# Packing small TensorE products into full or paired array tiles in a mixer, RWKV and attention kernel

## The diff under test

1. The high and low halves of the mLSTM gate rows (GRS) and of the attention decay (frs) are put on different partitions of one tile (rows 0 and 32; rows 0 and 64), with zeros between, and the selecting matrices sel4 and sel8 get a second copy on those partitions. One product over 36 or 72 rows takes the place of two over 4 or 8. GpSimd builds the taller matrices with one more select each; VectorE clears the two tiles.
2. The values of the attention are made for two heads at a time, after the odd head, with the products of the two heads alternating between the halves of the output partitions.
3. The RWKV state holds only the two 64x64 diagonal blocks of a pair. Its update takes two 64-column products in place of one of 128 columns, its uses take 64-row products, and VectorE's update of it is one operation on 256 columns in place of four on 128 with a mask.
4. In VectorE's order, the copies of the query and key items 3 to 7 move behind parts of the gate rows: item 3 behind the first direction, item 4 behind the second, items 5 to 7 behind the signal m_ready.

```diff
@@ -152,8 +152,8 @@
-        sel4 = at("sel4", [MH, MH, P], F32R, M0 + 8448)
-        sel8 = at("sel8", [FH, FH, P], F32R, M0 + 10496)
+        sel4 = at("sel4", [32 + MH, MH, P], F32R, M0 + 8448)
+        sel8 = at("sel8", [64 + FH, FH, P], F32R, M0 + 10496)
@@ -168,7 +168,7 @@
         SM = at("SM", [P, 2, 2, S], F32, A0 + 45120)
         GR = at("GR", [MH, 4, S], F32, A0 + 49216)
-        GRS = at("GRS", [MH, 4, S], F32R, A0 + 49216)
+        GRS = at("GRS", [32 + MH, 2, S], F32R, A0 + 49216)
         GA = at("GA", [MH, 8, S], F32, A0 + 53312)
         AT = at("AT", [P, 8, MH], F32, A0 + 61504)
@@ -199,7 +199,7 @@
         fp = at("fp", [P, 2, 384], F32, A0 + 36864)
         fr = at("fr", [FH, 3, S], F32, C0 + 4160)
-        frs = at("frs", [FH, 2, 384], F32R, M0 + 6400)
+        frs = at("frs", [64 + FH, 384], F32R, M0 + 6400)
         lora = at("lora", [P, 2, 512], F32, A0 + 24576)
         BK = at("BK", [P, NPAIR, NCH, 2, CH_T], F32, A0 + 40960)
...
@@ -387,7 +387,8 @@
             nc.gpsimd.memset(eps_c[:, 1:2], GN_EPS).then_inc(sem("consts_ready"), 1)
             link(nc.gpsimd.memset(plain(sel4[:, :, :]), 1.0))
-            keep(sel4[:, :, :], [[-1, MH], [0, P]], 0, 1, ALU.is_equal)
+            keep(sel4[0:32, :, :], [[-1, MH], [0, P]], 0, 1, ALU.is_equal)
+            keep(sel4[32:32 + MH, :, :], [[-1, MH], [0, P]], 0, 1, ALU.is_equal)
             link(nc.gpsimd.memset(mask_m[:, :, :, :], 1.0))
             for sb in range(NT):
@@ -407,7 +408,8 @@
 
             link(nc.gpsimd.memset(plain(sel8[:, :, :]), 1.0))
-            keep(sel8[:, :, :], [[-1, FH], [0, P]], 0, 1, ALU.is_equal)
+            keep(sel8[0:64, :, :], [[-1, FH], [0, P]], 0, 1, ALU.is_equal)
+            keep(sel8[64:64 + FH, :, :], [[-1, FH], [0, P]], 0, 1, ALU.is_equal)
 
             link(nc.gpsimd.memset(mask_f[:, :], 0.0))
@@ -744,8 +746,8 @@
             A(fr[:, 1, :], fr[:, 1, :], ACT.Ln, bias=eps_c[0:FH, 0:1]).then_inc(sem("log_act"), 1)
             act.wait_ge(sem("fr_ready"), 2)
-            A(frs[:, 0, 0:P], fr[:, 1, 0:P], ACT.Copy, scale=-float(FD) ** 0.5)
-            A(frs[:, 0, P:384], fr[:, 1, :], ACT.Copy, scale=-float(FD) ** 0.5).then_inc(sem("log_act"), 1)
+            A(frs[0:FH, 0:P], fr[:, 1, 0:P], ACT.Copy, scale=-float(FD) ** 0.5)
+            A(frs[0:FH, P:384], fr[:, 1, :], ACT.Copy, scale=-float(FD) ** 0.5).then_inc(sem("log_act"), 1)
             feed(FIRST["fox_v"] + 3)
 
@@ -767,7 +769,7 @@
                 act.wait_ge(sem("fpt_mm"), h + 1)
                 if h >= 2:
-                    act.wait_ge(sem("fo_mm"), h - 1)
+                    act.wait_ge(sem("fo_mm"), h // 2)
                 nc.scalar.copy(fpt[:, h % 2, :], PS[:, 4, 0:384]).then_inc(sem("fpt_ready"), 1)
 
@@ -787,7 +789,7 @@
             def yf_high(half):
 
-                act.wait_ge(sem("fo_mm"), 4 * half + 4)
+                act.wait_ge(sem("fo_mm"), 2 * half + 2)
                 nc.scalar.copy(YFH[:, 2 * half:2 * half + 2, :].rearrange("p c s -> p (c s)"), PS[:, 5, :]).then_inc(
                     sem("yfh_ready"), 1)
@@ -1205,10 +1207,7 @@
                     wait("at_ready_m", 1)
                 wait("w_ready", 2 * h - 2)
-                for part_ in range(2):
-                    last = mm(PS[:, 6 + h % 2, :], sel4[:, h, :], GRS[:, 2 * part_:2 * part_ + 2, :], start=part_ == 0,
-                              stop=part_ == 1)
-                last.then_inc(sem("mb_mm"), 1)
+                mm(PS[:, 6 + h % 2, :], sel4[:, h, :], GRS[:, :, :], start=True, stop=True).then_inc(sem("mb_mm"), 1)
 
             def numerators(e):
@@ -1331,7 +1330,7 @@
                     q = 2 * half + c
                     for h2 in range(2):
-                        last = mm(PS[64 * h2:64 * h2 + 64, 7, c * S:(c + 1) * S], plain(sel8[:, 2 * q + h2, 0:64]), rn8[:, :],
+                        last = mm(PS[64 * h2:64 * h2 + 64, 7, c * S:(c + 1) * S], plain(sel8[0:FH, 2 * q + h2, 0:64]), rn8[:, :],
                                   start=True, stop=True)
                 last.then_inc(sem("norm_mm"), 1)
@@ -1416,10 +1415,8 @@
                     mm(dst, fqk[b:b + 64, h // 2, t * P:(t + 1) * P], fqk[b:b + 64, 4 + h // 2, 0:n], start=(t == 0),
                        stop=False, skip_group_check=True)
-                for part_ in range(2):
-                    last = mm(PS[:, score_bank(h), 0:384], sel8[:, h, :], frs[:, part_, :], start=False,
-                              stop=part_ == 1, skip_group_check=True)
-                last.then_inc(sem("fs_mm"), 1)
+                mm(PS[:, score_bank(h), 0:384], sel8[:, h, :], frs[:, :], start=False, stop=True,
+                   skip_group_check=True).then_inc(sem("fs_mm"), 1)
 
             def f_transposes(h):
@@ -1428,17 +1425,18 @@
                 last.then_inc(sem("fpt_mm"), 1)
 
-            def f_values(h):
-                wait("fpt_ready", h + 1)
-                if h == 4:
+            def f_values(c):
+                wait("fpt_ready", 2 * c + 2)
+                if c == 2:
                     wait("yfl_ready", 1)
-                b = 64 * (h % 2)
                 for t in range(NT):
                     for sb in range(t + 1):
                         k = 0 if t == 0 else 1 + sb
-                        last = mm(PS[b:b + 64, 5, (h // 2 % 2) * S + t * P:(h // 2 % 2) * S + (t + 1) * P],
-                                  fv[:, sb, h * FD:(h + 1) * FD], fpt[:, h % 2, k * P:(k + 1) * P], start=(sb == 0),
-                                  stop=(sb == t))
+                        for h2 in range(2):
+                            h = 2 * c + h2
+                            last = mm(PS[64 * h2:64 * h2 + 64, 5, (c % 2) * S + t * P:(c % 2) * S + (t + 1) * P],
+                                      fv[:, sb, h * FD:(h + 1) * FD], fpt[:, h2, k * P:(k + 1) * P], start=(sb == 0),
+                                      stop=(sb == t))
                 last.then_inc(sem("fo_mm"), 1)
 
@@ -1481,7 +1479,7 @@
                         dst = PS[rows, 0, q * 64:(q + 1) * 64]
                         if c:
-                            mm(dst, CR[:, q, c, 0, :], S2[:, q, rows], start=True, stop=True)
+                            mm(dst, CR[rows, q, c, 0, :], S2[rows, q, :], start=True, stop=True)
                         last = mm(dst, PK[:, c, h2, q, 0:64], UV[:, c, q, rows], start=(c == 0), stop=True,
                                   skip_group_check=True)
@@ -1502,12 +1500,17 @@
                 if c < NCH - 1:
                     for q in range(NPAIR):
-                        last = mm(PS[:, 2, q * P:(q + 1) * P], BKT[:, c, q, :], UV[:, c, q, :], start=True, stop=True)
+                        for h2 in range(2):
+                            rows = slice(64 * h2, 64 * h2 + 64)
+                            last = mm(PS[rows, 2, q * 64:(q + 1) * 64], BKT[:, c, q, rows], UV[:, c, q, rows], start=True,
+                                      stop=True)
                     last.then_inc(sem("su_mm"), 1)
                 if c:
                     for q in range(NPAIR):
-                        mm(PS[:, 1, q * 64:(q + 1) * 64], S2[:, q, :], CR[:, q, c, 1, :], start=(q == 0), stop=True,
-                           skip_group_check=True)
+                        for h2 in range(2):
+                            rows = slice(64 * h2, 64 * h2 + 64)
+                            mm(PS[rows, 1, q * 64:(q + 1) * 64], S2[rows, q, :], CR[rows, q, c, 1, :], start=(q == 0),
+                               stop=True, skip_group_check=True)
                 for q in range(NPAIR):
                     for h2 in range(2):
@@ -1529,7 +1532,8 @@
                     solve(h // 2)
                 gate_part(24 + h)
-                f_values(h)
+                if h % 2:
+                    f_values(h // 2)
 
             def fox_item(c):
@@ -1751,6 +1755,7 @@
 
 
+            V.memset(plain(GRS[:, :, :]), 0.0)
             link(V.memset(ST[:, 127:128], 1.0))
             V.memset(v1[:, :, :, MDV:MDV + 1], 1.0)
@@ -1780,8 +1785,7 @@
             V.tensor_scalar(ST[:, 48:48 + RW_CHUNKS], vec[:, mu:mu + RW_CHUNKS], -1.0, 1.0, ALU.mult, ALU.add)
             V.tensor_scalar(ST[:, 100:104], vec[:, ka:ka + 4], -1.0, 1.0, ALU.mult, ALU.add)
-            for m in range(2, 6):
-                qk_copy(m)
+            qk_copy(2)
             wait("log_act", 3)
             for d in range(2):
@@ -1794,11 +1798,13 @@
                 link(V.tensor_tensor_scan(GA[:, 6 + d, order], GA[:, 4 + d, order], GA[:, 4 + d, order], 0.0, ALU.max,
                                           ALU.bypass))
-                qk_copy(6 + d)
+                qk_copy(3 + d)
             V.tensor_tensor(GA[:, 0:2, :], GA[:, 2:4, :], GA[:, 6:8, :], ALU.add)
-            link(V.tensor_copy(GRS[:, 0:2, :], GA[:, 6:8, :]))
-            V.tensor_tensor(GRS[:, 2:4, :], GA[:, 6:8, :], plain(GRS[:, 0:2, :]), ALU.subtract).then_inc(
+            link(V.tensor_copy(GRS[0:MH, :, :], GA[:, 6:8, :]))
```

(18 more changed lines are left out.)

## The program it belongs to

```python
# mLSTM: decay weights of a head need a row statistic of every token
m_t = jnp.maximum(log_inter, jnp.max(log_d, axis=-1))
d = jnp.exp(log_d - m_t[..., None])
...
# forgetting attention, per head
s = jnp.einsum('bhqd,bhkd->bhqk', q[:, :, q0:q1], k[:, :, :q1]).astype(jnp.float32) * scale
s = s + c[:, :, q0:q1, None] - c[:, :, None, :q1]
...
outs.append(jnp.einsum('bhqk,bhkd->bhqd', p, v[:, :, :q1]))
...
# RWKV-7 state, 64 x 64 per head
sa = jnp.einsum('bhij,bhj->bhi', state, -kk_t)
state = (state * w_t[:, :, None, :] + sa[..., None] * (kk_t * a_t)[:, :, None, :]
         + v_t[..., None] * k_t[:, :, None, :])
return state, jnp.einsum('bhij,bhj->bhi', state, r_t)
```

## The kernel as it stood

| | before |
|---|---|
| median of 3 runs | 1435.0 us (1434.68 to 1435.93) |
| the profiled execution's own time | 1435.93 us |
| its span in the profile | 1434.2 us |
| PE busy | 1397.6 us (97%) |
| DVE busy | 918.1 us (64%) |
| ACT busy | 872.0 us (61%) |
| POOL busy | 776.4 us (54%) |
| chain that ended last | PE 56%, POOL 20%, issue 14%, DVE 5% |
| granted TensorE clock, mean | 0.994 |

### One profiled run, no edit

The page is one execution under the profiler, slowest core; times in us unless marked ns, Lnnn a source line. Parts: engine busy times, 40 slices in busy tenths (PEclk is TensorE's granted clock), DMA queues, the critical chain, the costliest instruction groups (busy, mean ns, idle before and its releaser), DMA issues.

```text
span 1434.2 us, 28612 instructions
## 1 busy us (share of the span) xinstructions
PE 1397.6 (97%) x9434; PEld 1224.0 (85%) x9434; DVE 918.1 (64%) x1965; ACT 872.0 (61%) x1496; POOL 776.4 (54%) x348
## 2 busy tenths in 40 slices
PE   8999999999999999899999999999999999999997
PEld 7778888888887777689999999999998888888886
DVE  3774882215754644535999369999977776555555
ACT  5475774447656646556666768888874444444443
POOL 6966899876755514777999976776740000000000
PEclk9999999999999999999999999999999999999999
DMA  6634556545444312654555655665658767655652
GB/s 209 205 112 133 191 200 198 189 163 175 150 136 131 117 45 74 209 187 162 178 187 166 195 174 186 188 202 190 197 182 322 272 237 235 209 186 192 188 191 95
DMA packets 75352, 256.63 MB, mean 179 GB/s; under 512 B 8472, under 2 KB 8856, under 8 KB 75032
## 3 DMA queue, kind: packets, MB, share of 16 engines
q1 hardware_dynamic: 64192, 231.76, 49.5%
q10 hardware_dynamic: 11096, 24.00, 4.6%
HBM read 244.72 MB, written 11.01 MB: 178 GB/s over the span
## 4 chain that ended last, share of the span: by engine, by line
PE 56%; POOL 20%; issue 14%; DVE 5%; ACT 2%; DMA 2%; POOLq 0%; ACTq 0%; DVEq 0%; SPq 0%
PE PS L1077 49%; POOL WL L402 19%; PE PS L1638 2%; PE PS L1460 1%; DMA RAW<-weights 1%; DMA stage<-gates_rest 1%; PE PS L1417 0%; PE PS L1439 0%; DVE GA L1795 0%; ACT WH L460 0%; PE PS L1364 0%; DVE H L1985 0%; DVE GA L1794 0%; DMA fbias<-fox_bias 0%; DVE BK L1999 0%
## 5 line engine op out<-in xcount | busy, mean ns | idle before, releaser
L402 POOL TENSOR_TENSOR WL<-RAW,WH 128x1024 fp32r<-128x1024 f32 x306 | 754.5, 2478 | 278.4 <-ACT WH L460 197.7
L1077 PE MATMUL PS<-XHL,WH 128*128 128x256 f32 x2528 | 462.1, 284 | 4.5 <-POOL WL L402 1.8
L951 ACT CAST WH<-RAW 128x1024 fp32r<-128x1024 f32 x252 | 264.4, 1049 | 246.3 <-PE PS L1077 225.2
L1077 PEld LDWEIGHTS PS<-XHL,WH 128*128 128x128 f32 x2528 | 393.7, 192 | 11.2 <-issue 7.9
L1077 PE MATMUL PS<-XHL,WL 128*128 128x256 f32 x1264 | 357.5, 283 | 0.0
L460 ACT CAST WH<-RAW 128x1024 fp32r<-128x1024 f32 x184 | 191.2, 1047 | 109.3 <-PE PS L1077 96.2
L1077 PEld LDWEIGHTS PS<-XHL,WL 128*128 128x128 f32 x1264 | 242.3, 192 | 0.0
L2428 DVE TENSOR_TENSOR WL<-RAW,WH 128x1024 fp32r<-128x1024 f32 x128 | 156.8, 1225 | 126.3 <-ACT WH L951 126.2
L1077 PE MATMUL PS<-WH,CL 128*128 128x512 f32 x512 | 202.5, 396 | 0.0
L1077 PE MATMUL PS<-WL,CH 128*128 128x512 f32 x512 | 200.4, 391 | 0.0
L1077 PE MATMUL PS<-WH,CH 128*128 128x512 f32 x512 | 199.3, 389 | 0.0
(11 more groups left out here) (405 smaller groups left out, 1998.2 us busy)
## 6 DMA issues: line engine op xcount, KB each, us to landing
RAW<-weights SPq DMA_DIRECT2D x438, 512.0 KB, 3.7
gates_rest<-stage ACTq DMA_DIRECT2D x32, 272.0 KB, 4.6
stage<-gates_rest ACTq DMA_DIRECT2D x32, 272.0 KB, 4.2
H<-x SPq DMA_DIRECT2D x2, 512.0 KB, 4.6
LG<-rows ACTq DMA_DIRECT2D x2, 512.0 KB, 6.3
LB<-rows ACTq DMA_DIRECT2D x2, 512.0 KB, 9.4
x<-H ACTq DMA_DIRECT2D x1, 1024.0 KB, 3.9
HY<-x ACTq DMA_DIRECT2D x1, 1024.0 KB, 14.0
```

Of the source, the lines that this page charges most:

```text
L402: nc.gpsimd.tensor_tensor(WL[:, slot, :], RAW[:, slot, :], plain(WH[:, slot, :]), ALU.subtract).then_inc(w_lo, 1)
L951: nc.scalar.copy(WH[:, slot, :], RAW[:, slot, :]).then_inc(w_hi, 1)
L1077: last = mm(dst, a, b, start=start and k == 0, stop=stop and k == len(pairs) - 1)
```

## Expected

TensorE was taken to set the pace where the change acts. Gains of 7.1 us less a net 2.6 us stall from VectorE's new copy order gave 4.5 us less, 1430.5 us, range 1426.5 to 1434.

## On the chip

The edit cost 0.75% of the run time.

| | before | after |
|---|---|---|
| median | 1435.0 us (1434.3 to 1435.93, 7 runs) | 1443.73 us (1440.44 to 1449.08, 7 runs) |
| ratio to before | | 1.0075, 95% interval 1.0055 to 1.0095 |
| the profiled execution's own time | 1435.93 us | 1449.63 us |
| its span | 1434.2 us | 1447.9 us |
| PE busy | 1397.6 us (97%) | 1408.1 us (97%) |

The kernel became slower by 0.75%, about 11 us. PE is as busy as ever by its share; what changed is what it gets done, and at what clock. The profiled execution is about 6 us longer than the median one, and the executions of the changed kernel differ in mean granted clock, from 0.984 (this one) over 0.990 (the median one) to 0.993 (the fastest, 1440.44 us).

What follows compares the result with a forecast made beforehand.

Steps and rivals of the forecast that it cites:

- 7.1 us of gains: Attention and RWKV stage: state update 1.4 us, use of the state 0.7, values 2.6, selecting products 2.4, together 7.1 us saved.
- the step that failed: RWKV state products cut to 64 rows: only the use at L1509 was priced, 0.7 us saved; state_in had no term.
- The second term that failed: Eighth query/key item: TensorE stalls 3.5 us for the bank of the fourth, absorbs a later 0.86 us wait, 2.6 us net.
- The values of two heads: Attention values: two heads alternating should need about 0.95 us in place of 1.60, 2.6 us saved over four pairs.
- the state update: RWKV state update at L1505: rebuilt like L1514, 0.61 us for 1.09, saves 0.48 us in three chunks, 1.4 us.
- the use of the state in state_out: Use of the state at L1509: 0.84 us becomes 64x64 products at about 0.61 us, 0.7 us saved.
- the selecting product of an attention head: One selecting product less per head: at most half of 0.54 us, taken as 0.2 us for twelve heads, 2.4 us.
- The strongest way to the other side: Values and state update save nothing, GpSimd's extra select delays an item: 0.6 us more, 1435.6 us; slower had chance 0.06.

## Afterwards

### Why the prediction was wrong

It said 1430.5 us, 4.5 us faster: 7.1 us of gains in the attention and RWKV products and the selecting products, less 2.6 us for a wait of TensorE by the new order of VectorE's copies. The kernel took 1443.7 us, about 11 us slower by the ratio.

**The main cause, which the sum did not hold at all.** The change cuts every use of the RWKV state from 128 rows to 64. The sum priced one of the two uses, in state_out, as a gain of 0.7 us, and put the other, in state_in, at nothing without a reason. That is the step that failed. In state_in the product with the carried state now has 64 rows and alternates one by one with 128-row products. TensorE then changes its tile shape (64x64 against 128x64) at every product, and spends about 0.26 us on each instead of 0.08: three calls take 4.1 to 4.3 us each where the same products grouped by shape take 1.23 us, and where the kernel before has 1.26 us with the end of the values in it: about 8.8 us in all. The halved rows in state_in alone, put into the kernel before, made it slower by a ratio of 1.0122 (17.5 us, lower clock included). Grouping the products by shape in the changed kernel, in each call all of 64 rows first and then all of 128, brought the calls to 1.23 us and the kernel from 1.0075 to 0.9978 of the time before, about 14 us. With alternating shapes but different destinations the price per change was still 0.26 us, so it is the shape and not the destination; two products of one shape in a row took no longer there than one, so the price hangs on the change and not on the 64 rows. By the Trainium skill, "TensorEngine Tiling (Array Packing)", section Tiling Modes, Key Properties, "Changing tiling mode (not just tile) drains the TensorE"; the traces agree, and 0.26 us per change is what it cost here.

**The second part of it: the clock.** Behind each of the three slow calls the granted clock in the changed kernel's profile fell to 1.2 GHz and cost 3.4 us, 10.2 us together. What TensorE had done before each fall was the alternating stretch, in which it was never idle by its records. With the products grouped the clock stayed at full there. But 10.2 us is the figure of the profiled execution, which took 1449.6 us, 6 us over the median, with a mean clock of 0.984. The execution with the median time had 0.990 where the kernel before has 0.994: all its lower clock, that of the copy order included, is worth an estimated 6 us (0.004 x 1442 us). And when the alternation was put into the kernel before, with the same or with other destinations, the clock fell behind the first two calls and not behind the third. What decides whether it falls stays open. The Trainium skill, "TensorE: Matmul & The Clock Gate", section What's actually happening, says of the clock that "activity releases the throttle". The windows behind the wait of the copy order (told below) agree, 0.72 with the wait idle and 1.00 with it filled; the rows here add that a stretch which the profile counts as fully busy did not always keep the full clock.

**The copy order: the mechanism was right, its price too low.** The prediction had TensorE wait 3.5 us for the bank of the fourth item, and get 0.9 us back, 2.6 us net. The wait was 4.16 us, and the 0.9 us came back. But after the wait the next item, the eighth of queries and keys, ran at the lower clock and took 5.3 us in place of 2.9, which the sum did not have. 4.16 + 2.4 - 0.86 = 5.7 us, and the transposes of the gate rows, which follow the items on TensorE, began 5.7 us later than before (68.6 against 62.9 us). Alone in the kernel before, the new order cost 5.3 us (ratio 1.0037, interval 3.3 to 7.3 us); with products of no use filling the wait, the clock stayed at full, the item took 3.0 us, and the cost was 3.1 us (ratio 1.0022, with an overlapping interval). The second term that failed is this one, which priced a wait of TensorE by its length alone. In the changed kernel with state_in grouped, the new order and the old took 1433.47 and 1430.29 us; a difference of 3 us is hardly more than the 2.6 forecast, so what the term was short of lies between nothing much and about 3 us.

**The gains were about as forecast.** The values of two heads took 0.81 us against the 0.95 estimated, the state update 0.61 us and the use of the state in state_out 0.61 us, both as forecast, and the selecting product of an attention head 0.37 us in place of 0.54, 0.17 saved against 0.2. With state_in grouped and the copies in their old order the changed kernel was 5.9 us faster than before (ratio 0.9959, 3.9 to 7.9 us), where the sum of the gains was 7.1. These parts were measured together; none of them was run alone.

**The strongest way to the other side** was put at 1435.6 us: products that alternate between the output halves do not overlap, and one more select on GpSimd delays an item. That was the wrong mechanism. The halves did overlap (0.61 us for 16 records), and though the selects for the attention took 2.58 us in place of 1.08, TensorE had no gap from 60 to 100 us.

### What to carry to other kernels

Cutting a product down to the rows that hold data changes its tile shape. Before counting a gain, read which shapes stand next to it in TensorE's stream: group products of one shape, since here a change at every product made each take three times as long. And a wait or a slow stretch on TensorE is not priced by its length alone: look at the granted clock of the windows behind it, which in the profiled execution added 10.2 us to the 8.8 of the slow calls while the busy share stayed at 97%. Last, halving the rows of this product gained nothing even when grouped (1.23 us against 1.26), while in state_out, where the products with the state already stood in a block of their own, it saved 0.23 us a call (0.84 to 0.61).

### What the runs showed of the hardware

- The two records of a product take 0.077 us when products of one shape follow each other (16 records in 0.61 us). Where the next product has another shape (64x64 against 128x64) it begins 0.26 us after the first.
- The clock can fall after stretches in which the profile counts TensorE as fully busy (PE 4.00 of 4.00 us): behind three of three alternating calls in the changed kernel's profile, behind two of three in each of two others. A fall cost 3.4 us in five of these cases and 5.1 us in two.
- The length of VectorE's small operations on the gate rows goes with what GpSimd does: with GpSimd at work on items from 41.86 to 52 us the four of the second direction took 2.10, 2.77, 2.44 and 2.78 us before; after the change, with GpSimd idle from 42.97 to 48.03 us, the last three took 0.68, 0.41 and 0.68 us. The Trainium skill, "SBUF — State Buffer", section SBUF: two separate sides, has the two engines share a pair of ports that one of them holds for a whole instruction, as here where VectorE's operation has two SBUF inputs and GpSimd's reads SBUF; the trace agrees.
